# Weight blocks of 1 MB stored as two dense half blocks, read as 2 x 4 KB per partition

**Profile.** How to read it: one execution, slowest core, us unless ns; L and a number is a source line. 1 busy time by engine, 2 the same in 40 slices (tenths; PEclk the granted TensorE clock), 3 DMA queues, 4 the chain that set the end, 5 groups by cost and what they waited for, 6 DMA issues and landing times.

```text
span 616.0 us, 6273 instructions; the slowest of 8 cores (605.5 to 616.0 us)
## 1 busy us (share of the span) xinstructions
PE 543.6 (88%) x2474; PEld 289.4 (47%) x2474; DVE 181.6 (29%) x286; ACT 187.3 (30%) x311; POOL 47.7 (8%) x67
## 2 busy tenths in 40 slices
PE   4999999999999999999989999999877676775665
PEld 3887566666766657654644444443222121231211
DVE  3595525649554484644422000000000000000000
ACT  5572647665643574423321111010100010000000
POOL 1122001001211020123002000000000000000000
PEclk9888998999999999999989988889999999999999
DMA  7999999997788799989999999999999999999995
GB/s 234 330 327 349 342 331 307 350 325 282 260 267 309 266 338 327 349 301 328 324 348 340 331 348 347 328 340 337 340 347 341 345 332 326 353 349 346 328 349 180
DMA packets 29525, 198.71 MB, mean 323 GB/s; under 512 B 3336, under 2 KB 4232, under 8 KB 6328
## 3 DMA queue, kind: packets, MB, share of 16 engines
q1 hardware_dynamic: 28080, 195.31, 93.3%
q0 software_dynamic: 752, 2.27, 1.6%
q10 hardware_dynamic: 664, 0.73, 0.3%
HBM read 197.38 MB, written 0.92 MB: 322 GB/s over the span
## 4 chain that ended last, share of the span: by engine, by line
PE 62%; DMA 31%; ACT 2%; DVE 2%; issue 1%; POOL 1%; SPq 0%; ACTq 0%; DVEq 0%
PE acc L731 26%; DMA raw_R<-in_w_gate_up 11%; PE acc L719 10%; PE acc L720 9%; PE acc L721 9%; DMA raw_X<-in_w_down 6%; DMA raw_X<-in_w_gate_up 5%; DMA raw_R<-in_w_down 5%; DMA gxw<-in_gate_x_w 2%; PE acc L744 2%; DMA raw_R<-in_w_in 1%; DVE w_lo_R L1618 1%; PE aux L750 1%; PE aux L806 1%; POOL rs L576 1%
## 5 line engine op out<-in xcount | busy, mean ns | idle before, releaser
L731 PE MATMUL acc<-raw_R,x2T 128*64 128x512 f32 x552 | 133.9, 621 | 23.8 <-DMA raw_R<-in_w_gate_up 23.4
L1618 DVE TENSOR_TENSOR w_lo_R<-raw_R,w_hi 128x1024 fp32r<-128x1024 f32 x61 | 75.8, 1256 | 67.6 <-ACT w_hi L1235 67.5
L731 PEld LDWEIGHTS acc<-raw_R,x2T 128*64 128x64 f32 x552 | 39.0, 141 | 104.4 <-issue 69.7
L719 PE MATMUL acc<-w_hi,xT 128*128 128x512 f32 x188 | 78.6, 418 | 1.6 <-DVE xT L1260 1.3
L720 PE MATMUL acc<-w_lo_R,xT 128*128 128x512 f32 x188 | 75.7, 403 | 0.0
L721 PE MATMUL acc<-w_hi,xT 128*128 128x512 f32 x188 | 75.6, 402 | 0.0
L1235 ACT ACTIVATE w_hi<-raw_R 128x1024 fp32r<-128x1024 f32 x61 | 62.8, 1051 | 25.9 <-DMA raw_R<-in_w_in 15.0
L1590 DVE TENSOR_TENSOR hT<-gate,acc 128x256 f32<-128x256 f32 x11 | 4.6, 421 | 214.9 <-ACT gate L1207 214.9
L1202 ACT ACTIVATE accs<-acc,rs 128x512 f32<-128x512 f32 x22 | 15.1, 687 | 135.2 <-PE acc L731 129.9
L719 PEld LDWEIGHTS acc<-w_hi,xT 128*128 128x128 f32 x188 | 36.8, 196 | 18.5 <-issue 7.8
L731 PE MATMUL acc<-raw_R,hT 128*64 128x512 f32 x128 | 31.2, 603 | 14.2 <-DMA raw_R<-in_w_down 14.2
(11 more groups left out here) (223 smaller groups left out, 512.5 us busy)
## 6 DMA issues: line engine op xcount, KB each, us to landing
raw_R<-in_w_gate_up SPq DMA_DIRECT2D x65, 1024.0 KB, 31.8
raw_R<-in_w_in SPq DMA_DIRECT2D x37, 1024.0 KB, 23.1
raw_X<-in_w_gate_up SPq DMA_DIRECT2D x15, 1024.0 KB, 32.9
raw_R<-in_w_down SPq DMA_DIRECT2D x15, 1024.0 KB, 32.7
raw_R<-in_w_out SPq DMA_DIRECT2D x14, 1024.0 KB, 8.8
raw_W<-in_w_gate_up SPq DMA_DIRECT2D x8, 1024.0 KB, 33.7
raw_R<-in_xk_w SPq DMA_DIRECT2D x4, 1024.0 KB, 10.2
raw_R<-in_xq_w SPq DMA_DIRECT2D x4, 1024.0 KB, 15.3
```

The lines of the kernel that those rows point to most:

```text
L719: pe.matmul(to, x_h, hi[:, k, :], start=first, stop=False)
L731: mm = pe.matmul(bank(g)[k * T:(k + 1) * T, :], stationary(g, tiles[n]), raw_of(c)[:, k, :], start=i == 0, stop=n >= len(tiles) - KT)
L1618: dve.tensor_tensor(lo_of(w), raw_of(w), w_hi[:, n % RING].bitcast(F32), ALU.subtract).then_inc(lo_ready, KT)
```

**Old kernel.**

- measured times (three runs): 614.9, 614.77 and 650.14 us
- span of the profiled execution, slowest core: 616.0 us
- spans of the eight cores in it: 605.5 to 616.0 us
- TensorE matmul busy: 543.6 us (88%)
- ScalarE, VectorE, GpSimd busy: 187.3, 181.6, 47.7 us
- SyncE's DMA queue: 28080 packets, 195.31 MB, 93.3% of 16 DMA engines' span
- HBM read: 197.38 MB
- chain that ended last: TensorE 62%, DMA 31%

**Computes.**

```python
def reference(x, mem, ...):
    h = rmsnorm(x, attn_norm)
    q, k, v, xr, yr = split(h @ w_in)                 # 2048 x 5120
    o_attn = diff_attention(q, k, v, rel_bias, lam)   # block-causal
    o_rnn = rmsnorm(rg_lru_branch(xr, ...) * gelu(yr), rnn_out_norm)
    x = x + concatenate([o_attn, o_rnn]) @ w_out      # 2048 x 2048
    x = x + memory_cross_attention(rmsnorm(x), mem, xq_w, xk_w, xv_w, ..., xo_w)
    g, u = split(rmsnorm(x, ffn_norm) @ w_gate_up)    # 2048 x 11264
    return x + (silu(g) * u) @ w_down                 # 5632 x 2048
```

**Change tried.** On the host, the 8 KB of a partition are no longer together: a block is stored as `[2, 128, 4 KB]`, first the two upper tiles of all partitions (512 KB), then the two lower ones. A whole-block load becomes one transfer with two pieces of 4 KB per partition, 512 KB apart in HBM, where it was one piece of 8 KB. The transfers of half a block (`HALVED`) read 512 KB of consecutive bytes, where they read 4 KB out of every 8 KB. Destinations in SBUF, number of transfers, waits and all other engines' programs stay.

```diff
                 elif pair_of(c) in HALVED:
-                    h = i % 2 * KT * NB
-                    sp.dma_start(raw_of(c).rearrange("p k n -> p (k n)"), A[weight][n][:, h:h + KT * NB])\
+                    h = i % 2
+                    sp.dma_start(raw_of(c).rearrange("p k n -> p (k n)"), A[weight][n][h])\
                       .then_inc(loaded[LOADED[c][0]], 16)
                 elif c in AFTER:
-                    sp.dma_start(raw[slot].rearrange("p k n -> p (k n)"), A[weight][n]).then_inc(loaded[LOADED[c][0]], 16)
+                    sp.dma_start(raw[slot].rearrange("p (h k) n -> p h (k n)", h=2), A[weight][n].rearrange("h p x -> p h x")).then_inc(loaded[LOADED[c][0]], 16)
...
     def blocks(a):
 
         k, n = a.shape
-        return np.ascontiguousarray(a.reshape(k // (2 * KT * P), 2 * KT, P, n // NB, NB).transpose(3, 0, 2, 1, 4).reshape(-1, P, 2 * KT * NB))
+        halves = a.reshape(k // (2 * KT * P), 2, KT, P, n // NB, NB).transpose(4, 0, 1, 3, 2, 5)
+        return np.ascontiguousarray(halves.reshape(-1, 2, P, KT * NB))
```

**After the run.** The kernel now needs 1.0% more time.

The changed kernel takes 622.21 us, the kernel before 615.74 us (medians of six runs each): ratio 1.0105, 95% interval 1.0088 to 1.0121. It is slower by about 1%, 6.5 us. One of the six runs of the kernel before, 650.14 us, was slow and is left out of the ratio.

A forecast was written before the change was run, and what follows sets the result against it. The prediction took the weight stream to bound the kernel from about 300 us on, and TensorE before. Its sum was 614.9 + 0 us, with the rate's answer to the new addresses open: forecast 615 us, between 605 and 634.

The forecast's parts named there:

- main term: Weight stream over the last 310 us: the rate's answer to 4 KB pieces 512 KB apart, put at 0 us.
- What bounds the kernel: From about 300 us the weight stream at 339 to 342 GB/s; before that TensorE, hiding small changes of load rate.
- That a cost per packet hides behind a limit of the memory: Steady stretch: 340 GB/s is a limit of memory shared by all cores, so a cost per packet adds 0.
- missing term: Last 310 us: a change of the stream's rate, left open in the sum; 1% of it is 3.1 us.
- The strongest way to slower: Last 310 us: about 39 ns per packet, 31 us, about 646 us; chance 0.20 for slower by over 2%.
- The dense half blocks: Half-block loads at the start and the end: touch only some 2.5 MB, below 1 us.
- The doubled pieces on SyncE: Load issue on SyncE: may double, stays far below the 3.1 us that a 1 MB load takes at 340 GB/s.

The follow-up runs named there:

- the two later profiles with 8 KB pieces: Against the kernel before: 8 KB pieces at a pitch of 16 KB, ratio 1.0020; only the four half-loaded blocks as dense halves, ratio 1.0022.

**Why the prediction was right in range and wrong in its main term.**

The measured outcome: 622.2 us, 1.05% slower (1.0088 to 1.0121). The main cause is the size of the packets. Each load now moves 8 KB per partition as two packets of 4 KB, and in the stretch from 300 us to the end, where the kernel waits for weights, the stream runs at 330.0 GB/s where it ran at 340.3, or at 336 in the two later profiles with 8 KB pieces. With pieces of 4 KB that together fill the same dense 1 MB as before, the kernel took 1.0123 times as long at 330.4 GB/s; with pieces of 8 KB at a pitch of 16 KB it took 1.0020 times (0.9999 to 1.0042). So the number of packets makes the difference and the 512 KB between the pieces does not.

The forecast of 615 us held within its range of 605 to 634 us because the range left room for a changed rate; the sum itself had nothing for it.

- **What bounds the kernel: right in the main.** The prediction said that the weight stream sets the time from about 300 us on, and that a change of its rate is hidden before. With the FFN's weights alone in 4 KB pieces, 59% of the blocks, the kernel took 1.0127 times as long (1.0094 to 1.0160), all of the slowdown. But the slack behind which the rest hides is smaller than "before 300 us" says. It lies between 100 and 300 us: from 100 to 200 us the DMA share of the slowest core was 0.88 before and 0.97 after, while from 20 to 100 us the DMA share of the kernel before was already 1.00, at 333 GB/s. With pieces of 2 KB the share was 1.01 from 100 to 300 us, nothing was hidden any more, and the kernel took 1.057 times as long.
- **That a cost per packet hides behind a limit of the memory: wrong, and this is the step that failed.** The prediction set the rate's change to 0 because slices of up to 410 GB/s appear near 606 us, where 4 KB packets land, above the steady 340. It picked the high slices: the mean of the same 6 us was 322 GB/s. Slices of up to 437 GB/s are in the changed kernel too, in its last microseconds and in the middle of its steady stretch, at a steady rate of 330. Slices of 0.15 us cannot say what a 4 KB packet costs. The trace of the kernel before could not show it either: between 300 and 600 us it had no 4 KB packets. The other half of the step, that 340 is not the limit of a core's own engines, fits what was seen: once core 7 had almost finished (22 GB/s), core 6 moved its 4 KB packets at 408 GB/s for 3 us. What does not follow from a limit that the cores share is that it stays the same for smaller packets; it was 330 with 4 KB and 315 with 2 KB.
- **The size of the missing term.** With 16 engines, 8 KB take 8192 x 16 / 340.3 = 385 ns of an engine before, and 8192 x 16 / 330.0 = 397 ns after: 12 ns for one packet more. Against the two kernels with 8 KB pieces that ran beside the other variants (335.8 and 336.3 GB/s, 390 ns) it is 7 ns. This is the fairer comparison, as TensorE's mean clock was 0.98 to 1.00 in both of them and in the changed kernel, and 0.96 to 0.97 in the profile before. So a byte takes 1.8 to 3.1% more time, which is 6 to 10 us over some 310 us; 6.5 us were measured. The prediction gave the exchange rate of 1% for 3.1 us itself, and put 0% into it.
- **The strongest way to slower: right in kind, too large in size.** The prediction's rival took 39 ns per packet from the first 12 us, 31 us in all. With pieces of 2 KB, three packets more, 8 KB take 8192 x 16 / 315.4 = 416 ns, so 25 to 30 ns more than at 8 KB, 8 to 10 ns per packet. The rival was about four times too large. The first 12 us mix in small packets and the start of the stream, and the reading is unsteady in itself: the same 2.43 MB took 69.7% of the engines' time before and 76.0% after. The Trainium skill, "DMA: Bandwidth & Descriptors", section "Why small descriptors are slow (HBM only)", names a fixed overhead of about 3 cycles per packet on the engine's internal bus, 32 B to a cycle. An estimate from that page: 8 KB take 259 cycles as one packet and 262 as two, 1.2% more, and 268 as four, 3.5% more. The runs agree in direction and show 1.5 to 2.7 times as much, 1.8 to 3.1% and 6.5 to 7.9% more time.
- **The dense half blocks: small, as said.** The prediction put them below 1 us. With these four blocks alone changed the kernel took 1.0022 times as long (1.0009 to 1.0035), 0.6 to 2.2 us; whether it is below 1 us stays open. The loads of half blocks are also more than the 2.5 MB named for the start and the end: they are five of 512 KB at the start and two at the end, 3.5 MB.
- **The doubled pieces on SyncE: free, as said.** An issue that waits for nothing takes 0.37 us after and 0.33 before, beside some 3.1 us per load.

What stays open: what limits the stream at 340 GB/s with all cores reading, and why smaller packets lower that limit. A run with fewer cores reading was not tried; the 3 us of core 6 are the only look at it. The Trainium skill, "HBM Reference", section "Specifications (TRN2)", puts a core's share at about 358 GB/s while both cores of a pair stream; the 340 measured here is below it. Also open is why the later profiles with 8 KB pieces ran at 336 in place of 340 GB/s in this stretch, with loads that are the same there; they had less idle time before it, and the timed runs ended within 0.2% of the same time. So the rates of single profiles are good to about 1%.

**What to carry to other kernels.**

Where a kernel waits for a stream of weights at a DMA share of 1.00, keep the longest contiguous piece per partition: halving 8 KB to 4 KB cost 2 to 3% of the rate and 1% of the kernel's time, and quartering it 6 to 7% of the rate and 5.7% of the time, while moving 8 KB pieces to a pitch of 16 KB cost nothing measurable. Multiply such a loss by the stretch that is bound by the stream, not by the run; but add up the idle DMA time before it, since a larger loss uses that up and then counts in full. A few slices of 0.15 us with a high rate are no evidence on what a packet costs; take the mean over a steady stretch, on all cores.

**What the runs showed of the hardware that was not expected.**

- Two blocks interleaved in steps of 4 KB, so that a load reads every other 4 KB of 2 MB: 222 GB/s from 20 to 100 us, 278 and 274 in the next two stretches of 100 us, and 329 from there on (slowest core), with the same number of packets as the changed kernel; the kernel took 1.105 times as long. Interleaved in steps of 8 KB it took 1.0020 times as long. The slow and the fast stretches fall together on the cores compared: 151 and 153 GB/s from 30 to 40 us, 295 and 310 from 80 to 90 us. The cause was not isolated.
- The time from issue to landing of a steady load fell from 33 us with 8 KB pieces to 23 with 4 KB and 17 with 2 KB, with the DMA engines full in all three: fewer bytes wait in the queue when the pieces are smaller (rate times this time: some 11, 7.6 and 5.5 MB). No cost of it showed apart from that of the rate. Slowest core, 420 to 500 us, with 8, 4 and 2 KB pieces:

```profile
raw_R<-in_w_gate_up SPq DMA_DIRECT2D x19, 1024.0 KB, 33.4
raw_R<-in_w_gate_up SPq DMA_DIRECT2D x20, 1024.0 KB, 22.9
raw_R<-in_w_gate_up SPq DMA_DIRECT2D x18, 1024.0 KB, 17.4
```
